# Attention on one core: the value product of an item ahead of the transposes of the next item

## What was changed

In PE's instruction stream, in each step of the attention, the transposes of item n+1 are issued behind the value product of item n instead of ahead of it. The orders of ACT and DVE, the buffers and all waits stay as they are.

```diff
                 for n in range(item, item + count):
                     if n + 2 < item + count:
                         scores(n + 2)
-                    if n + 1 < item + count:
-                        transposes(n + 1)
                     _, i, g = ITEMS[n]
                     nk = 4 if i < NT else 2
                     pe.wait_ge(s["pt_act"], n + 1)
@@
                     last.then_inc(s["o_ps"], 1)
+                    if n + 1 < item + count:
+                        transposes(n + 1)
                 item += count
```

## The computation

```python
s_lat = einsum(q, k_lat) * scale + bias        # or a window mask
s_ctx = einsum(q, k_ctx) * scale
p = softmax(concatenate([s_lat, s_ctx]))       # windowed heads: and a sink
o = einsum(p_lat, v_lat) + einsum(p_ctx, v_ctx)
# context queries (first layer only): keys are the context alone
```

## Where the time went without the edit

| what | value |
|---|---|
| median of 3 runs | 3239.94 us (3239.58 to 3253.25) |
| the profiled execution: its own time / its span | 3251.33 us / 3249.5 us |
| PE (TensorE) busy | 2934.7 us, 90% |
| DVE (VectorE) busy | 1134.1 us, 35% |
| ACT (ScalarE) busy | 704.5 us, 22% |
| mean granted TensorE clock | 0.952 of full speed |
| value matmuls (L1904) | 480 records, 222 / 275 / 422 ns (min / median / max) |
| transposes (L1882) | 240 records, 272 / 273 / 474 ns |

### Its profile

The page is one execution under the profiler, slowest core; times in us unless marked ns, Lnnn a source line. Parts: engine busy times, 40 slices in busy tenths (PEclk is TensorE's granted clock), DMA queues, the critical chain, the costliest instruction groups (busy, mean ns, idle before and its releaser), DMA issues.

```text
span 3249.5 us, 41524 instructions
## 1 busy us (share of the span) xinstructions
PE 2934.7 (90%) x16084; PEld 2425.5 (75%) x16084; DVE 1134.1 (35%) x1705; ACT 704.5 (22%) x1331; POOL 1257.1 (39%) x531
## 2 busy tenths in 40 slices
PE   8989789999897999599997888999979999788797
PEld 7967568789675786488886777788868888676696
DVE  2823733237237232500224263200340013425336
ACT  3432111134221211210112142210131111213211
POOL 4700000057000000366664503466645666562586
PEclk9999989999998999799999977999989999899899
DMA  6555431344554312322221202122222223230353
GB/s 225 182 207 225 190 130 40 130 173 173 218 220 181 130 41 103 124 98 93 101 92 67 89 1 65 65 97 93 101 78 79 102 90 103 66 116 27 105 179 129
DMA packets 67459, 383.89 MB, mean 118 GB/s; under 512 B 19072, under 2 KB 20736, under 8 KB 21888
## 3 DMA queue, kind: packets, MB, share of 16 engines
q1 hardware_dynamic: 66464, 379.19, 32.6%
q10 hardware_dynamic: 864, 2.84, 0.2%
HBM read 380.96 MB, written 1.05 MB: 118 GB/s over the span
## 4 chain that ended last, share of the span: by engine, by line
issue 30%; POOL 10%; POOLq 9%; PE 4%; DMA 2%; DVE 1%; SPq 1%; ACT 1%; DVEq 0%; ACTq 0%
POOL m_ws L1645 9%; POOLq L1644 7%; DMA m_ring<-in_panels 2%; PE m_bank L1752 1%; POOL m_ws L1663 1%; POOLq L1657 1%; SPq L1598 1%; POOLq L1662 1%; PE m_bank L1904 0%; PE m_bank L1689 0%; DVE m_ws L2146 0%; PE m_bank L1690 0%; PE m_bank L1691 0%; PE m_bank L1882 0%; PE m_bank L1869 0%
## 5 line engine op out<-in xcount | busy, mean ns | idle before, releaser
L1689 PE MATMUL m_bank<-m_aT,m_ws 128*128 128x512 f32 (+1 forms) x1664 | 604.0, 363 | 21.9 <-POOL m_ws L1645 6.3
L1690 PE MATMUL m_bank<-m_aT_low,m_ws 128*128 128x512 f32 (+1 forms) x1664 | 601.6, 362 | 0.0
L1691 PE MATMUL m_bank<-m_aT,m_ws 128*128 128x512 f32 (+1 forms) x1664 | 601.4, 361 | 0.0
L1645 POOL TENSOR_TENSOR m_ws<-m_ring,m_ws 128x2048 fp32r<-128x2048 f32 x127 | 592.6, 4666 | 18.7
L337 POOL TENSOR_TENSOR m_ws<-m_ring,m_ws 128x2048 fp32r<-128x2048 f32 x48 | 221.0, 4613 | 596.8 <-ACT m_ws L806 596.8
L1752 PE MATMUL m_bank<-m_ws,m_hs 128*128 128x512 f32 x1848 | 422.5, 390 | 4.3 <-POOL m_ws L1663 1.5
L1752 PEld LDWEIGHTS m_bank<-m_ws,m_hs 128*128 128x128 f32 x1848 | 346.1, 188 | 80.0 <-issue 7.6
L1689 PEld LDWEIGHTS m_bank<-m_aT,m_ws 128*128 128x128 f32 x1664 | 315.9, 190 | 73.6 <-issue 18.1
L1691 PEld LDWEIGHTS m_bank<-m_aT,m_ws 128*128 128x128 f32 x1664 | 316.1, 190 | 47.7
L1690 PEld LDWEIGHTS m_bank<-m_aT_low,m_ws 128*128 128x128 f32 x1664 | 316.1, 190 | 47.0
L1656 POOL TENSOR_TENSOR m_small<-m_small 128x1 f32<-128x1 f32 x158 | 32.8, 208 | 821.2 <-PE m_bank L1691 455.4
(11 more groups left out here) (355 smaller groups left out, 4002.9 us busy)
## 6 DMA issues: line engine op xcount, KB each, us to landing
m_ring<-in_panels SPq DMA_DIRECT2D x352, 1024.0 KB, 4.9
m_bias<-in_rpb SPq DMA_DIRECT2D x48, 64.0 KB, 2.4
m_hT<-in_ln_rows ACTq DMA_DIRECT2D x2, 1024.0 KB, 7.9
m_con<-in_con SPq DMA_DIRECT2D x1, 1408.0 KB, 12.4
m_memT<-in_memT SPq DMA_DIRECT2D x1, 1024.0 KB, 5.6
x_tok<-in_x SPq DMA_DIRECT2D x1, 1024.0 KB, 14.3
m_ctx_tok<-in_ctx SPq DMA_DIRECT2D x1, 1024.0 KB, 5.0
out<-x_tok SPq DMA_DIRECT2D x1, 1024.0 KB, 4.0
```

The source lines that it names most:

```text
L1645: nc.gpsimd.tensor_tensor(ws[:, p, 1, :], ring[:, p, :], ws[:, p, 0, :].bitcast(F32), ALU.subtract)\
L1689: mm(out, w, a, start=start, stop=False)
L1690: mm(out, w, a_low, start=False, stop=False)
L1691: return mm(out, w_low, a, start=False, stop=stop)
```

## A guess before measuring

A loop through three engines, none full, was taken to bound both attention stages, wholly on the path. Large items 9 us and small 2.5 us, together about 12, gave 3252 us; range 3243 to 3270, 8 times in 10.

## Measured

Slower: a run takes 0.84% more time than it did.

The changed kernel took 3276.57 us (median of 10 runs, 3255.45 to 3288.45), the kernel before 3246.33 us beside it (10 runs, 3234.07 to 3257.56). The ratio is 1.0084, with a 95% interval of 1.0057 to 1.0112: slower by about 27 us (the two medians differ by 30.2). The profiled execution took 3280.33 us. The kernel before does not take one time: in a later round of 31 of its executions, 11 took 3228 to 3243 us at a mean granted clock of 0.955 to 0.960, and 20 took 3249 to 3260 us at 0.949 to 0.954; the profiled one, with 3251.33 us and 0.952, is like the 20.

A forecast was written before the change was run, and what follows sets the result against it.

The forecast's parts named there:

- Direction and chain: Both attention stages: value product put first waits for ACT's copy, delaying transposes, DVE's copy and next maxima; slower, 0.4%.
- a change within half a per cent: Whole kernel: the outcome that the time moves by at most half a per cent; chance 0.62.
- The size of the longer loop: Large attention items: two items take 9.83 us instead of 9.08, so 0.37 us more each, 9 us over 24.
- the old pace: Large attention items before the change: two items take 9.08 us, 4.54 us each.
- The small items: The 12 attention items with 256 keys: same order, half the work, 0.2 us more each, 2.5 us together.
- The base: Whole kernel before the change: 3239.94 us, the time to which the predicted loss was added.
- The clock: PE in the attention stages: its clock level, put at nothing in the sum to 3252 us.
- the strongest way to a larger loss: Attention: PE's longer gaps bring the lower clock to eight large items more, some 3 us each, ending at 3276 us.
- The mechanism in that sentence: PE in attention: longer gaps lower its clock, at which 16 value matmuls take 3.52 instead of 1.90 us.

## Afterwards

### Why the prediction was wrong

An item is a block of 128 queries with two heads; a large one has 512 keys, a small one 256. The value product multiplies an item's transposed probabilities with the values.

**The main cause.** The kernel lost about 27 us (ratio 1.0084), and about 20 of them are PE's clock. Of the 29.0 us between the two profiled executions, the trace finds 26.5 in the attention stages, 24.3 of these in the large items, where the granted clock went from 0.97 and 0.94 (layer 0 and layer 1) to 0.79 and 0.74. With the new order kept and an unused matmul of 256 columns put into PE's gap, the clock in these items rose to 0.97 and 0.95, and they took 109.8 us instead of 130.2, with more work on PE; the whole kernel went to 3243.5 us, a ratio of 0.9981. Some 17 us of that gain lie in the small items (57.5 to 40.4 us), which had been at the lower level before the change too. The same unused matmul in the old order gave 0.9974, so that it hardly gains anything of its own that could hide a loss. A second way to keep the clock up, value matmuls of twice the width with nothing put into PE's gaps, gave 112.0 us for these items and a ratio of 0.9983. The order by itself accounts for at most the rest, 4.0 us in these items (109.8 against 105.8 before).

**Direction and chain: right,** though a change within half a per cent was given the better chance (0.62, and 0.35 for slower). The prediction said that the value product is never ready ahead of the next item's transposes, because ACT copies its input behind the next exponentials; so that putting it first holds up the transposes, DVE's copy of them and the next maxima. The trace shows it: in layer 0 DVE's copy waited 41.0 us for the transposes in 22 waits, and 3.9 us in 3 before. With the clock held up by the unused matmul it still waited 20.2 us in 23.

**The size of the longer loop: too large.** It was put at 0.37 us an item, 9 us over the 24 large items. With the clock held it measured 4.0 us. The pair of items that the old pace was read from took 4.54 us each and was a fast one: the value products of ten large items in layer 0 start 4.71 us apart before (1870.97 to 1913.35 us, nine steps), and 4.82 us apart in the new order with the unused matmul (1866.56 to 1909.90). One turn of a loop was taken for its mean.

**The small items: right in size, by luck.** Given 2.5 us for a longer loop, they lost 2.1. But PE ran at the lower clock there before and after and was full (55.95 us busy of 57.46), so that the waits of the loop hardly counted; its busy time itself grew by 2.5 us, from 53.48.

**The base: too low.** The sum started from 3239.94 us, the median of three runs of the kernel before; ten runs gave 3246.33. That is 6.4 of the 24.6 us between 3252 and the measured 3276.57.

**The clock: the step that failed.** The sum was taken with PE at the upper level, and the clock was put at nothing in it. It stood only in the sentence on the strongest way to a larger loss, with eight large items at the lower level and 3276 us, and the range ended at 3270. What was kept as the exception came in both layers and cost about 20 us: in layer 0 a value product took 3.30 us (at 1890.96, behind 1.70 us of standing still) where others took 2.00. That the kernel then took 3276.57 us, as in that sentence, is partly luck: the base under it was 6.4 us too low, and the loop 5 us too dear. The kernel before had already shown how near the lower level was. Where it goes over to small items the clock fell behind a gap of 1.27 us, and from there to the end of the stage its mean was 0.52:

```profile
1917.15 1.57 PE L1882 MATMUL m_bank<-m_con,m_prob 128*128 128x128 f32 x8 [1.27 <-ACT m_small L2048]
```

**The mechanism in that sentence was only half right.** It said that longer gaps bring the clock down. The old order with ACT slowed by two more copies an item had gaps of 1.56 and 0.81 us, two items took 10.08 us, and the clock held at 0.95 and 0.91, with one fall in layer 1 behind a gap of 1.89 us; and the kernel before itself has a gap of 2.25 us (at 2973.65) behind which the value products ran at the upper level. So gaps of this length need not do it. Nor does it suffice that gap and value product are neighbours: with the unused matmul between value product and transposes the gap stayed next to the value product (1.42 us at 1889.42), and the clock was 0.91 and 0.88. With value matmuls of twice the width PE still had gaps of 1.27 and 0.52 us and hardly more busy time (2.05 us a value product against 2.00), and the clock was 0.97 and 0.92. And in layer 1 of the changed kernel the clock, low at the start of the stage, stayed low for some 16 us in which PE had no gap. What the chip weighs, and how the order enters, these runs leave open. They show that the new order lost the clock, and that more work for PE, put in three different places, brought it back in full or for the most part.

The Trainium skill has such a case on the page "TensorE: Matmul & The Clock Gate", in the section "A second HAM failure mode: psum-queue depth-cycling": short idle times of TensorE between groups of matmuls, frequent enough, make its clock swing between the two levels, and throughput suffers. The trace agrees: with the change, consecutive value products in layer 0 took 2.00, 3.30 and 2.14 us; but the old order with ACT slowed shows that such idle times need not do it (gaps of 1.56 and 0.81 us at 0.95). On that page the idle comes from cycling PSUM queues; here it is the wait for ACT's copy.

### What to carry to other kernels

Before moving work within PE's stream, price the change twice, at the upper and at the lower clock level. Where the kernel is already seen to drop within the same stage, as here, the lower price belongs in the sum and not in a footnote. To find out whether a loss is a clock loss, put a matmul that nothing uses into the gap, into both orders: if more work makes the new one faster and the granted clock of the stretch rises, it was. And read the pace of a pipelined loop over many turns, since neighbouring turns differ, and the base from more than three runs where they spread by 14 us.

### What was not expected of the hardware

The clock can stay low while PE is busy. In the small items of the kernel before, PE was busy for 53.48 of 55.32 us at a granted clock of 0.52, and the clock did not rise again within the stretch. With an unused matmul of 256 columns in each large item (old order; the last two stand at the change to the small items), the same small items ran at 1.00 with PE busy for 30.80 of 36.52 us, a smaller share. Why the clock did not come back is not known from these runs.

A value product of twice the width was almost free. Its 16 records took 2.05 us with 128 columns and 2.00 with 64, and their weight loads 1.86 us in both, which fits that the loads set the pace.
